# Second attention's output weights by row halves, the first half's products behind the turns

## The chip, the cores and the metric

The kernel runs on one core of one Trainium2 chip. The metric is the device time of one execution in microseconds (us), the median of three runs. The engines are named as in the profile: PE multiplies matrices, DVE and ACT work on vectors, POOL is the fourth compute engine, SP issues the loads of weights.

## The reference, cut to what matters

The program is one long chain: two layers of a first model, then a second model whose first layer holds the attention that is changed. Sixteen heads (eight latent ones, `h` 0 to 7, and eight grouped-query ones, `h` 8 to 15, which share two key heads) attend from 512 positions to 768 (256 of a context, 512 of the stream), and the joined heads (1024 columns) go through one output matrix of 1024 by 1024.

```python
def block_attention(q, k, v):            # per block of 128 queries
    s = einsum('bqhgd,bkhd->bhgqk', qblk, k) * scale
    p = softmax(s, axis=-1)
    return einsum('bhgqk,bkhe->bqhge', p, v)

o_lat = concatenate([
    block_attention(lat[0], k_mla, v_mla).reshape(B, S, 512),     # latent heads
    block_attention(lat[3], k_gqa, v_gqa).reshape(B, S, 512)],    # grouped-query heads
    axis=-1) @ w_out                                              # 1024 x 1024
x = x + g1 * o_lat
x = x + g2 * sq_relu_mlp(modulate(x, norm2_g, sh2, sc2), mlp_w1, mlp_w2)
```

So the first 512 rows of `w_out` meet the latent heads only, and the last 512 rows the grouped-query heads only.

## The kernel before, in words

Each engine has a program of its own, written out by hand in order; an engine executes its program in that order, and `wait_ge` holds it until another engine has signalled. The stream lies in SBUF as eight tiles `Hs[:, k, :]` of 128 rows by 512 positions. Products are made from numbers split into a high and a low half of fewer bits: `three` issues three matmuls (high by high, low by high, high by low) for one product, with stationary tiles of 128 by 128 and 512 columns moving.

**Weights.** `loads` is the plan of weight loads, in the order in which SP issues them, each 128 by 2048 (1 MB). A load lands in one of two buffers `raw`. ACT copies it to a high half `wh` (`w_hi`), DVE subtracts that from the raw data into a low half `wl` (`w_lo`); there are three places of `wh` and `wl`. Both helpers work one load ahead: `w_hi(tag)` converts whatever of the plan is not yet converted, up to the load behind `tag`. A place is free when the load three earlier has been used; a raw buffer is free when the load two earlier has its low half.

**The rounds.** The attention goes over 64 blocks (`BLOCKS2`: a pair of heads, then four query blocks of both). The loop in `second_attention` takes two blocks a pass; a pass with `i` is called round `i` here (`i` = 0, 2, ..., 62). Rounds up to 30 turn and sum latent heads, rounds 32 to 62 grouped-query heads. In round `i` PE issues: the scores of blocks `i+2` and `i+3` (`b_scores`, PSUM banks 0 to 3, which wait for the exponentials of `i` and `i+1`); the turn of block `i` (`b_turn`: six transposes of the weights of 128 by 128, four into one bank and two into another, drawn by `take` from banks 4 to 6); the values of blocks `i-2` and `i-1` (`b_values`, into bank 7); the turn of block `i+1`; and, while heads are still to be made, parts of the next pair's keys and queries (`built`).

DVE issues in a round: two reciprocals and two scalings (`weights`, which release the turns of `i` and `i+1`), every fourth round a low half of a finished tile of outputs (`om_low`), the maxima of blocks `i+2` and `i+3` (`maximum`), and the copies out of the second turn bank (`out`). ACT issues: the copy out of the first turn bank of block `i` (`b_out`), the two exponentials (`b_exp`), `b_out` of block `i+1`, and every fourth round the high half of a tile of outputs (`om_hi`). In grouped-query rounds the second bank of odd blocks is copied by ACT, that of even ones by DVE.

**The output weights.** Four loads `aw` hold all 1024 rows and 256 columns each. PE begins tile 0 of the output in round 62 (`first_out`) where no further scores are left, in pieces between the last turns and values; behind the values come the remaining pieces and tiles 1 to 7, each eight products (24 matmuls). DVE adds each finished tile times its gate to `Hs` (`add_h`, signal `h_aw`), ACT and DVE make the next norm's operands and squares from it (`stream`, `early_low`), and PE goes on with `shift_products` and the first product of the feed-forward part.

Of the kernel before, what the change touches and what calls it, by code (L numbers as in the profile page):

```python
# [128 lines left out]
def loads():  # L129
# [4 lines left out]
    def load(tag, done, *pieces, split=True):  # L134
        p = max(x[2] for x in pieces)
        n = sum(x[-1] for x in pieces)
        out.append((tag, pieces, p, n, split, done))

    def piece(name, l, r0, kt, c0, nc, p=128):
        return (name, l, p, r0, kt, c0, nc, kt * nc)  # L140
# [10 lines left out]
    for l in range(2):  # L151
# [10 lines left out]
        for f in range(12):  # L162
            br, j = divmod(f, 4)
# [23 lines left out]
    for h in range(8):  # L187
        both = [piece(B, 0, 128 * k, 1, 128 * (h + x), 64) for k in range(2) for x in range(2)]
        load(("hd", h), ("sum", ("hq", h)), piece("a_w_q_b_2", 0, 0, 3, 96 * h, 96), *(both if h % 2 == 0 else ()))
    for j in range(4):  # L190
        load(("aw", j), ("sum", ("aw", 2 * j + 1)), piece("a_w_out_2", 0, 0, 8, 256 * j, 256))
    mlp(2, 0, "mlp_w1_2", "mlp_w2_2")

    for j in range(12):
# [173 lines left out]
def rest_made(i):  # L368

    return ("b_ev", (i, 1)) if BLOCKS2[i][0] >= 8 and i % 2 else ("b_ed", i)  # L370
# [9 lines left out]
def build(nc, aps, bufs, ctx, plan, offset):  # L380
# [25 lines left out]
    def ps(key, n=512, p=128, o=0):  # L406
        b = book.bank[key] if book.counted else 0
        return PS[0:p, 512 * b + o:512 * b + o + n]
# [18 lines left out]
    def U(k):  # L427
        return (UH[:, k, :], UL[:, k, :])
# [17 lines left out]
    def pair(tag, o, n=128):  # L446
        if tag == ("cs",):
            return FB[:, CS + o:CS + o + n], FB[:, CS + 2048 + o:CS + 2048 + o + n]
        if tag == ("ct",):
            return HB[:, o:o + n], HB[:, 2048 + o:2048 + o + n]  # L450
        i = index[tag]
        a = (place[i] % PLACES) * RAWN + o
        return (wh[0:plan[i][2], a:a + n], wl[0:plan[i][2], a:a + n])
# [118 lines left out]
    def tensor_program(p):  # L572
# [3 lines left out]
        def take(key, *frees, of=range(8), held=False):  # L576
            b = next(x for x in spare if x in of)
            spare.remove(b)
            if not held:
                spare.append(b)  # L580
            for e in freed[b]:
                p.wait_ge(*e)
            freed[b] = frees
            book.bank[key] = b
            return b
# [6 lines left out]
        def three(out, pair_w, pair_x, start, stop):  # L592
            (a, b), (x, y) = pair_w, pair_x
            p.matmul(out, a, x, start, False)
            p.matmul(out, a, y, False, False)
            return p.matmul(out, b, x, False, stop)

        def group(key, out, items):
            n = len(items)
            for i, (w, x, made) in enumerate(items):  # L600
                for e in made:
                    p.wait_ge(*e)
                three(out, w, x, i == 0, i == n - 1)
            p.then_inc("sum", key)
# [357 lines left out]
        def second_attention():  # L962
# [179 lines left out]
            def b_turn(i):  # L1142
                for x in range(2):
                    key = ("bt", i, x)
                    take(key, ("b_ev", i) if x == 0 else rest_made(i), of=range(4, 7))
                    p.wait_ge("b_p", i)
                    for k in range((4, 2)[x]):
                        a = 768 * (i % 3) + 512 * x + 128 * k
                        p.transpose(ps(key, 128, o=128 * k), PB[:, a:a + 128], ident)
                    p.then_inc("sum", key)  # L1150
# [26 lines left out]
                    for x, part in SPREAD[q]:  # L1177
                        head(h + x, part)

            def first_out(k0, k1):  # L1180

                key = ("aw", 0)
                if k0 == 0:
                    p.wait_ge("w_lo", ("aw", 0))
                    take(key, ("h_aw", 0), of=(0,))
                for k in range(k0, k1):
                    p.wait_ge("om_lo", k)
                    three(ps(key), pair(("aw", 0), 256 * k), U(k), k == 0, k == 7)
                if k1 == 8:
                    p.then_inc("sum", key)  # L1190

            b_scores(0, 1)
# [1 line left out]
            for i in range(0, 64, 2):  # L1194
                if i + 2 < 64:
                    b_scores(i + 2, i + 3)
                else:
                    first_out(0, 2)
                b_turn(i)
                if i:  # L1200
                    b_values(i - 2, i - 1)
                b_turn(i + 1)
                if i + 2 < 64:
                    built(i + 2)
            first_out(2, 4)
            b_values(62, 63)
            first_out(4, 8)
            for j in range(4):
                p.wait_ge("w_lo", ("aw", j))
                for m in range(1 if j == 0 else 0, 2):  # L1210
                    key = ("aw", 2 * j + m)
                    take(key, ("h_aw", 2 * j + m))
                    group(key, ps(key), [(pair(("aw", j), 256 * k + 128 * m), U(k), [("om_lo", k)]) for k in range(8)])

        def hyena():
            low, high = range(4), range(4, 8)
# [115 lines left out]
    def scalar_program(a):  # L1332
# [354 lines left out]
        def second_attention():  # L1687
# [143 lines left out]
            for i in range(0, 64, 2):  # L1831
                b_out(i)
                if i + 2 < 64:
                    b_exp(i + 2)
                    b_exp(i + 3)
                b_out(i + 1)
                if i:
                    om_hi(i - 1)
                if i + 2 < 64:
                    built(i + 2)  # L1840
            om_hi(63)
            for j in range(4):
                w_hi(("aw", j))
                for k in (2 * j, 2 * j + 1):
                    stream(7, k)

        def om_hi(i):
            h, q = BLOCKS2[i]
# [114 lines left out]
        for l in range(2):  # L1963
            a.wait_ge("sum", ("lam", l))
            x = XS[:, 16 + 6 * l:22 + 6 * l]
# [21 lines left out]
    def vector_program(v):  # L1987
# [505 lines left out]
        def second_attention():  # L2493
# [133 lines left out]
            def out(i):  # L2627
# [4 lines left out]
                    v.wait_ge("sum", ("bv", i - 4))  # L2632
                v.tensor_copy(fa(PT + 768 * (i % 4) + 512, 256), ps(("bt", i, 1), 256)).then_inc("b_ed", i)

            def om_low(i):
                h, q = BLOCKS2[i]
                if h % 2 and q == 3:
                    v.wait_ge("om_hi", h // 2)
                    v.tensor_tensor(UL[:, h // 2, :], ps(("bo2", h // 2)), UH[:, h // 2, :].bitcast(F32), SUB).then_inc("om_lo", h // 2)
# [9 lines left out]
            for i in range(0, 64, 2):  # L2649
                weights(i)  # L2650
                weights(i + 1)
                if i > 2:
                    om_low(i - 3)
                if i + 2 < 64:
                    maximum(i + 2)
                    maximum(i + 3)
                built(i)
                out(i)
                out(i + 1)
            om_low(63)  # L2660
            for j in range(4):
                w_lo(("aw", j))
                for k in (2 * j, 2 * j + 1):
                    v.wait_ge("sum", ("aw", k))
                    v.wait_ge("h_pl", (1, k))
                    add_h("h_aw", k, ps(("aw", k)), k, MOD[:, 0, 16 + k, 0:1])
                    if k:
                        early_low(7, k - 1)
            early_low(7, 7)

        def hyena():
# [136 lines left out]
        for l in range(2):  # L2808
            q, k = at[("lam_q1", l)], at[("lam_k1", l)]
# [352 lines left out]
```

## Time and profile before

| | us |
|---|---|
| three runs, median (lowest to highest) | 3221.11 (3220.85 to 3222.41) |
| the profiled execution | 3219.1 |
| its span in the trace | 3217.3 |
| PE busy in the span | 3147.4 |
| DVE busy | 1985.5 |
| ACT busy | 1224.9 |
| rounds 34 to 60, from the first score to the first output product | 69.99 |
| output products behind the last values | 40.98 |

A profile of one execution lists every instruction with its start and duration. The end of a matmul is modelled, so a run of matmuls is measured from the start of one to the start of the next. "Idle" in front of a row is the time in which its engine did nothing, with the engine and tile that ended it. A wait counts only on the engine that holds up the others at that place.

### The profile page before, as it was taken

What the parts mean: (1) busy time and instruction counts of PE and PEld (TensorE: products, weight loads), DVE (VectorE), ACT (ScalarE), POOL (GpSimd) and SP (SyncE); (2) the same over time, 40 slices, a digit from 0 to 9 for tenths busy, and PEclk for the clock granted to TensorE, in tenths of its full rate; (3) what the DMA queues carried; (4) which work ended last, traced back from release to release, by engine and by line L of the source; (5) the groups of instructions that cost most, each with busy time, mean ns of one, the idle gap of its engine ahead of it and who ended that gap; (6) DMA issues with size and microseconds to landing.
All of it is one profiled execution on the core that took longest, in us unless ns stands there. A gap on an engine that the chain in (4) does not pass through costs nothing.

```text
span 3217.3 us, 36433 instructions
## 1 busy us (share of the span) xinstructions
PE 3147.4 (98%) x14951; PEld 2553.0 (79%) x14951; DVE 1985.5 (62%) x2667; ACT 1224.9 (38%) x1644; POOL 590.2 (18%) x461
## 2 busy tenths in 40 slices
PE   9999999999999999999999999999999999999998
PEld 6877788888887777888888766777888788878886
DVE  7555657656665566677656568665565589863433
ACT  4234442233433334422244355543343443342222
POOL 1000000000100010799951000002333001000000
PEclk9999999999999999999999999999999999999999
DMA  3222233454222223355432000022334222222221
GB/s 124 82 93 80 87 141 144 161 205 165 101 86 79 83 95 104 140 198 194 161 114 79 31 25 27 27 99 102 128 113 149 105 105 79 105 84 100 92 104 66
DMA packets 55621, 342.40 MB, mean 106 GB/s; under 512 B 5984, under 2 KB 7840, under 8 KB 18208
## 3 DMA queue, kind: packets, MB, share of 16 engines
q1 hardware_dynamic: 54080, 337.46, 29.2%
q8 instruction: 118, 1.93, 0.2%
q10 hardware_dynamic: 1376, 2.62, 0.2%
q14 instruction: 47, 0.39, 0.0%
HBM read 327.47 MB, written 12.58 MB: 106 GB/s over the span
## 4 chain that ended last, share of the span: by engine, by line
PE 76%; POOL 10%; DVE 9%; ACT 3%; issue 2%; DMA 0%; DVEq 0%; ACTq 0%; POOLq 0%
PE PS L264 75%; POOL FA L273 10%; DVE wl L273 1%; ACT PB L270 1%; DVE UL L273 1%; PE PS L267 1%; DVE FA L281 1%; DVE SC L273 1%; DVE PB L273 1%; DVE SC L281 1%; DVE PS L273 1%; ACT UH L270 1%; ACT wh L270 1%; DVE ST L293 0%; ACT FA L270 0%
## 5 line engine op out<-in xcount | busy, mean ns | idle before, releaser
L264 PE MATMUL PS<-UH,wh 128*128 128x512 f32 (+1 forms) x2104 | 831.0, 395 | 7.4 <-DVE wl L273 3.6
L264 PE MATMUL PS<-UL,wh 128*128 128x512 f32 (+1 forms) x2104 | 817.2, 388 | 0.0
L264 PE MATMUL PS<-UH,wl 128*128 128x512 f32 (+1 forms) x2104 | 817.1, 388 | 0.0
L273 DVE TENSOR_TENSOR wl<-raw,wh 128x2048 fp32r<-128x2048 f32 (+2 forms) x255 | 560.1, 2198 | 402.1 <-ACT wh L270 402.0
L264 PE MATMUL PS<-RH,wh 128*128 128x512 f32 (+2 forms) x1640 | 648.0, 395 | 15.1 <-DVE RL L281 5.7
L264 PE MATMUL PS<-RH,wl 128*128 128x512 f32 (+2 forms) x1640 | 640.8, 391 | 0.0
L264 PE MATMUL PS<-RL,wh 128*128 128x512 f32 (+2 forms) x1640 | 640.7, 391 | 0.0
L270 ACT ACTIVATE wh<-raw 128x2048 fp32r<-128x2048 f32 (+2 forms) x255 | 452.6, 1780 | 242.0 <-DMA raw<-in_wall 180.0
L264 PEld LDWEIGHTS PS<-UH,wh 128*128 128x128 f32 x2104 | 395.8, 188 | 113.2 <-issue 17.7
L264 PEld LDWEIGHTS PS<-UH,wl 128*128 128x128 f32 x2104 | 395.9, 188 | 82.7
L264 PEld LDWEIGHTS PS<-UL,wh 128*128 128x128 f32 x2104 | 396.0, 188 | 82.2 <-issue 3.8
L273 POOL TENSOR_TENSOR PB<-PB,SC 128x512 f32<-128x512 f32 x94 | 161.5, 1718 | 1294.8 <-ACT SC L270 1292.2
L264 PEld LDWEIGHTS PS<-RH,wh 128*128 128x128 f32 (+1 forms) x1640 | 309.6, 189 | 88.2 <-issue 11.3
L264 PEld LDWEIGHTS PS<-RL,wh 128*128 128x128 f32 (+1 forms) x1640 | 309.9, 189 | 65.2 <-issue 1.7
L264 PEld LDWEIGHTS PS<-RH,wl 128*128 128x128 f32 (+1 forms) x1640 | 309.3, 189 | 65.9
L273 POOL TENSOR_TENSOR FA<-FA 128x256 f32<-128x256 f32 (+3 forms) x286 | 327.2, 1144 | 165.9 <-PE PS L264 144.2
L270 ACT ACTIVATE SC<-PS 128x512 f32<-128x512 f32 (+3 forms) x146 | 81.6, 559 | 315.0 <-PE PS L264 248.3
L270 ACT ACTIVATE SC<-SC 128x512 f32<-128x512 f32 x96 | 60.6, 632 | 337.1 <-DVE SC L281 272.9
L270 ACT ACTIVATE FA<-PS 128x512 f32<-128x512 f32 (+5 forms) x175 | 93.8, 556 | 209.6 <-PE PS L264 105.6
L281 DVE SCALAR_TENSOR_TENSOR FA<-FA 128x1024 f32<-128x1024 f32 (+2 forms) x116 | 158.6, 1367 | 7.3
L281 DVE SCALAR_TENSOR_TENSOR Hs<-PS,MOD,Hs 128x512 f32<-128x512 f32 x80 | 59.4, 748 | 159.5 <-PE PS L264 159.5
L273 DVE TENSOR_TENSOR UL<-SC,UH 128x512 fp32r<-128x512 f32 x112 | 87.7, 783 | 110.6 <-ACT UH L270 110.4
(215 smaller groups left out, 3167.3 us busy)
## 6 DMA issues: line engine op xcount, KB each, us to landing
raw<-in_wall SPq DMA_DIRECT2D x224, 1024.0 KB, 4.8
FA<-in_wmod SPq DMA_DIRECT2D x48, 1024.0 KB, 4.9
raw<-in_wall SPq DMA_DIRECT2D x29, 512.0 KB, 3.6
kspec<-FA SPq DMA_DIRECT2D x8, 1024.0 KB, 7.0
FA<-kspec SPq DMA_DIRECT2D x8, 1024.0 KB, 6.8
PB<-in_window SPq DMA_DIRECT2D x16, 256.0 KB, 4.6
Hs<-in_xT ACTq DMA_DIRECT2D x4, 512.0 KB, 8.1
FA<-in_w SPq DMA_DIRECT2D x4, 512.0 KB, 5.7
```

The costliest lines, as they stand in the source:

```text
L264: return self.put(self.eng and self.eng.matmul(out, w, x, start=start, stop=stop, skip_group_check=True))
L267: return self.put(self.eng and self.eng.transpose(out, in_, ident))
L270: return self.put(self.eng and self.eng.activation(out, in_, func, **kw))
L273: return self.put(self.eng and self.eng.tensor_tensor(out, a, b, op))
L281: return self.put(self.eng and self.eng.scalar_tensor_tensor(out=out, in0=a, scalar=s, in1=b, op0=op0, op1=op1, **kw))
```

## The change

The four loads `aw` (all rows, 256 columns) become two loads `al` (rows 0 to 511, 512 columns each) and two loads `ah` (rows 512 to 1023). Their number and size stay: four of 1 MB. The products of the first half, `low_out(m)` for the eight output tiles, go into rounds 34 to 60 behind the second turn: six matmuls a round, two rounds for a tile; tile 7 goes where `first_out` was, in round 62 and in front of the last values. They accumulate in bank 6, so the turns keep banks 4 and 5 from block 32 on. DVE adds each finished tile to the stream inside the rounds (38, 42, ..., 62, in front of `out(i)`, and once behind the loop) with signal `h_al`, which also frees bank 6 for the next tile. Behind the last values, `high_out(m)` has four products a tile instead of eight, and DVE adds these in a second step. The conversions of `al` 1 and of `ah` 0 come at the end of rounds 22 and 26 on ACT and DVE; `al` 0 is converted where `aw` 0 was, and `ah` 1 and the first feed-forward load behind the rounds.

```diff
--- before.py
+++ after.py
@@ -187,8 +187,10 @@
     for h in range(8):
         both = [piece(B, 0, 128 * k, 1, 128 * (h + x), 64) for k in range(2) for x in range(2)]
         load(("hd", h), ("sum", ("hq", h)), piece("a_w_q_b_2", 0, 0, 3, 96 * h, 96), *(both if h % 2 == 0 else ()))
-    for j in range(4):
-        load(("aw", j), ("sum", ("aw", 2 * j + 1)), piece("a_w_out_2", 0, 0, 8, 256 * j, 256))
+    for j in range(2):
+        load(("al", j), ("sum", ("al", 4 * j + 3)), piece("a_w_out_2", 0, 0, 4, 512 * j, 512))
+    for j in range(2):
+        load(("ah", j), ("sum", ("aw", 4 * j + 3)), piece("a_w_out_2", 0, 512, 4, 512 * j, 512))
     mlp(2, 0, "mlp_w1_2", "mlp_w2_2")
 
     for j in range(12):
@@ -1142,7 +1144,7 @@
             def b_turn(i):
                 for x in range(2):
                     key = ("bt", i, x)
-                    take(key, ("b_ev", i) if x == 0 else rest_made(i), of=range(4, 7))
+                    take(key, ("b_ev", i) if x == 0 else rest_made(i), of=range(4, 7 if i < 32 else 6))
                     p.wait_ge("b_p", i)
                     for k in range((4, 2)[x]):
                         a = 768 * (i % 3) + 512 * x + 128 * k
@@ -1177,16 +1179,28 @@
                     for x, part in SPREAD[q]:
                         head(h + x, part)
 
-            def first_out(k0, k1):
-
-                key = ("aw", 0)
-                if k0 == 0:
-                    p.wait_ge("w_lo", ("aw", 0))
-                    take(key, ("h_aw", 0), of=(0,))
-                for k in range(k0, k1):
+            def low_out(m, *ks):
+
+                key = ("al", m)
+                if ks[0] == 0:
+                    p.wait_ge("w_lo", ("al", m // 4))
+                    take(key, ("h_al", m), of=(6,))
+                for k in ks:
                     p.wait_ge("om_lo", k)
-                    three(ps(key), pair(("aw", 0), 256 * k), U(k), k == 0, k == 7)
-                if k1 == 8:
+                    three(ps(key), pair(("al", m // 4), 512 * k + 128 * (m % 4)), U(k), k == 0, k == 3)
+                if ks[-1] == 3:
+                    p.then_inc("sum", key)
+
+            def high_out(m, *ks):
+
+                key = ("aw", m)
+                if ks[0] == 4:
+                    p.wait_ge("w_lo", ("ah", m // 4))
+                    take(key, ("h_aw", m))
+                for k in ks:
+                    p.wait_ge("om_lo", k)
+                    three(ps(key), pair(("ah", m // 4), 512 * (k - 4) + 128 * (m % 4)), U(k), k == 4, k == 7)
+                if ks[-1] == 7:
                     p.then_inc("sum", key)
 
             b_scores(0, 1)
@@ -1195,22 +1209,23 @@
                 if i + 2 < 64:
                     b_scores(i + 2, i + 3)
                 else:
-                    first_out(0, 2)
+                    low_out(7, 0, 1)
                 b_turn(i)
                 if i:
                     b_values(i - 2, i - 1)
                 b_turn(i + 1)
                 if i + 2 < 64:
                     built(i + 2)
-            first_out(2, 4)
+                if 34 <= i < 62:
+                    low_out((i - 34) // 4, *((2, 3) if i % 4 == 0 else (0, 1)))
+            low_out(7, 2, 3)
             b_values(62, 63)
-            first_out(4, 8)
-            for j in range(4):
-                p.wait_ge("w_lo", ("aw", j))
-                for m in range(1 if j == 0 else 0, 2):
-                    key = ("aw", 2 * j + m)
-                    take(key, ("h_aw", 2 * j + m))
-                    group(key, ps(key), [(pair(("aw", j), 256 * k + 128 * m), U(k), [("om_lo", k)]) for k in range(8)])
+            for m in range(2):
+                high_out(m, 4, 5, 6)
+            for m in range(2):
+                high_out(m, 7)
+            for m in range(2, 8):
+                high_out(m, 4, 5, 6, 7)
 
         def hyena():
             low, high = range(4), range(4, 8)
@@ -1838,11 +1853,13 @@
                     om_hi(i - 1)
                 if i + 2 < 64:
                     built(i + 2)
+                if i in (22, 26):
+                    w_hi(("al", (i - 22) // 4))
             om_hi(63)
-            for j in range(4):
-                w_hi(("aw", j))
-                for k in (2 * j, 2 * j + 1):
-                    stream(7, k)
+            for k in range(8):
+                if k % 4 == 0:
+                    w_hi(("ah", k // 4))
+                stream(7, k)
 
         def om_hi(i):
             h, q = BLOCKS2[i]
@@ -2632,6 +2649,11 @@
                     v.wait_ge("sum", ("bv", i - 4))
                 v.tensor_copy(fa(PT + 768 * (i % 4) + 512, 256), ps(("bt", i, 1), 256)).then_inc("b_ed", i)
 
+            def low_out(m):
+                v.wait_ge("sum", ("al", m))
+                v.wait_ge("h_pl", (1, m))
+                add_h("h_al", m, ps(("al", m)), m, MOD[:, 0, 16 + m, 0:1])
+
             def om_low(i):
                 h, q = BLOCKS2[i]
                 if h % 2 and q == 3:
@@ -2655,17 +2677,22 @@
                     maximum(i + 2)
                     maximum(i + 3)
                 built(i)
+                if i >= 38 and i % 4 == 2:
+                    low_out((i - 38) // 4)
                 out(i)
                 out(i + 1)
+                if i in (22, 26):
+                    w_lo(("al", (i - 22) // 4))
+            low_out(7)
             om_low(63)
-            for j in range(4):
-                w_lo(("aw", j))
-                for k in (2 * j, 2 * j + 1):
-                    v.wait_ge("sum", ("aw", k))
-                    v.wait_ge("h_pl", (1, k))
-                    add_h("h_aw", k, ps(("aw", k)), k, MOD[:, 0, 16 + k, 0:1])
-                    if k:
-                        early_low(7, k - 1)
+            for k in range(8):
+                if k % 4 == 0:
+                    w_lo(("ah", k // 4))
+                v.wait_ge("sum", ("aw", k))
+                v.wait_ge("h_al", k)
+                add_h("h_aw", k, ps(("aw", k)), k, MOD[:, 0, 16 + k, 0:1])
+                if k:
+                    early_low(7, k - 1)
             early_low(7, 7)
 
         def hyena():
```

SP's rows and POOL's stand in the same order before and now.

PE, one grouped-query round. `PS<-CO,PB` are transposes of a turn, `PS<-FA 64x128` values, `PS<-FA 128x512` scores, `PS<-UH,wh` and its like output products. Before, from the first turn to the next scores:

```order
L267 MATMUL PS<-CO,PB 128x128 [waits s_b_p,s_b_ed]
L267 MATMUL PS<-CO,PB 128x128 x3
L267 MATMUL PS<-CO,PB 128x128 [waits s_b_ev]
L267 MATMUL PS<-CO,PB 128x128
L264 MATMUL PS<-FA 64x128 [waits s_b_ev]
L264 MATMUL PS<-FA 64x128 x11
L267 MATMUL PS<-CO,PB 128x128 [waits s_b_p]
L267 MATMUL PS<-CO,PB 128x128 x3
L267 MATMUL PS<-CO,PB 128x128 [waits s_b_ev]
L267 MATMUL PS<-CO,PB 128x128
L264 MATMUL PS<-FA 128x512 [waits s_b_exp]
```

The same engine now, from the values to the next scores, in a round that begins an output tile:

```order
L266 MATMUL PS<-FA 64x128 x12
L269 MATMUL PS<-CO,PB 128x128 [waits s_b_p,s_b_ev]
L269 MATMUL PS<-CO,PB 128x128 x3
L269 MATMUL PS<-CO,PB 128x128 [waits s_b_ed]
L269 MATMUL PS<-CO,PB 128x128
L266 MATMUL PS<-UH,wh 128x512 [waits s_h_al]
L266 MATMUL PS<-UL,wh 128x512
L266 MATMUL PS<-UH,wl 128x512
L266 MATMUL PS<-UH,wh 128x512
L266 MATMUL PS<-UL,wh 128x512
L266 MATMUL PS<-UH,wl 128x512
L266 MATMUL PS<-FA 128x512 [waits s_b_exp]
```

Six products stand between the second turn and the scores, and the second part of that turn waits for DVE's copy of the block just before it (`s_b_ed`), where it waited for an older copy.

DVE in a grouped-query round, before, from the maxima to the next weights (`TENSOR_REDUCE` is a maximum, `COPY` is `out(i)`, the rows on `PB` are `weights`):

```order
L293 TENSOR_REDUCE ST<-PS 128x1 [waits s_sum] x2
L278 TENSOR_SCALAR ST<-ST,MOD 128x1 [waits s_dve_step]
L293 TENSOR_REDUCE ST<-PS 128x1 [waits s_sum]
L277 TENSOR_SCALAR ST<-ST,MOD 128x1 [waits s_dve_step]
L284 COPY FA<-PS 128x256 [waits s_sum]
L290 RECIPROCAL ST<-ST 128x1 [waits s_b_exp]
L277 TENSOR_SCALAR PB<-PB,ST 128x768 [waits s_dve_step]
```

Now, in round 38:

```order
L295 TENSOR_REDUCE ST<-PS 128x1 [waits s_sum] x2
L280 TENSOR_SCALAR ST<-ST,MOD 128x1 [waits s_dve_step]
L295 TENSOR_REDUCE ST<-PS 128x1 [waits s_sum]
L279 TENSOR_SCALAR ST<-ST,MOD 128x1 [waits s_dve_step]
L283 SCALAR_TENSOR_TENSOR Hs<-PS,MOD,Hs 128x512
L286 COPY FA<-PS 128x256 [waits s_sum]
L292 RECIPROCAL ST<-ST 128x1 [waits s_b_exp]
```

The add to the stream stands between the maxima and the copy for which the turn waits.

DVE at the end of round 22, before (the copies are `out(22)` and `out(23)`):

```order
L277 TENSOR_SCALAR ST<-ST,MOD 128x1 [waits s_dve_step]
L284 COPY FA<-PS 128x256 [waits s_sum] x2
L290 RECIPROCAL ST<-ST 128x1 [waits s_b_exp]
L277 TENSOR_SCALAR PB<-PB,ST 128x768 [waits s_dve_step]
L290 RECIPROCAL ST<-ST 128x1 [waits s_b_exp]
```

Now:

```order
L279 TENSOR_SCALAR ST<-ST,MOD 128x1 [waits s_dve_step]
L286 COPY FA<-PS 128x256 [waits s_sum] x2
L275 TENSOR_TENSOR wl<-raw,wh 128x2048 [waits s_w_hi]
L292 RECIPROCAL ST<-ST 128x1 [waits s_b_exp]
L279 TENSOR_SCALAR PB<-PB,ST 128x768 [waits s_dve_step]
```

A conversion of a whole load stands in front of the next round's weights, and waits for ACT's half of it.

## Rows read from the trace of the kernel before

**Rows 1.** The page, part 1: busy time, share of the span, instructions.
```profile
PE 3147.4 (98%) x14951; PEld 2553.0 (79%) x14951; DVE 1985.5 (62%) x2667; ACT 1224.9 (38%) x1644; POOL 590.2 (18%) x461
```

**Rows 2.** Busy time by stretch: PE, PEld, DVE, ACT, POOL, PEclk, DMA share, GB/s.
```profile
1988.71:2058.70 69.99, 64.60 (x616) 46.74 (x617) 60.56 (x144) 48.57 (x101) 0.00 (x0) 1.00 0.01 2
2066.02:2107.00 40.98, 40.98 (x183) 33.90 (x181) 18.72 (x18) 16.54 (x19) 7.78 (x6) 1.00 0.30 104
```

**Rows 3.** Timeline of PE, rounds 34 and 38: start, duration, operation, idle before.
```profile
1988.71 1.56 PE L264 MATMUL PS<-FA 64*128 64x512 f32 x8 [0.24 <-ACT PB L270]
...
1999.03 1.56 PE L264 MATMUL PS<-FA 64*128 64x512 f32 x8 [0.24 <-ACT PB L270]
2000.52 0.87 PE L267 MATMUL PS<-CO,PB 128*128 128x128 f32 x6
2001.32 1.53 PE L264 MATMUL PS<-FA 128*64 128x128 f32 x24
2002.78 0.87 PE L267 MATMUL PS<-CO,PB 128*128 128x128 f32 x6
2003.89 1.56 PE L264 MATMUL PS<-FA 64*128 64x512 f32 x8 [0.24 <-ACT PB L270]
```

**Rows 4.** Timeline of PE, rounds 60 and 62 and the output products.
```profile
2058.07 0.87 PE L267 MATMUL PS<-CO,PB 128*128 128x128 f32 x6
2058.70 0.48 PE L264 MATMUL PS<-UH,wh 128*128 128x512 f32 x1
...
2060.18 0.81 PE L267 MATMUL PS<-CO,PB 128*128 128x128 f32 x6
...
2066.02 0.50 PE L264 MATMUL PS<-UH,wh 128*128 128x512 f32 x1
...
2107.00 0.17 PE L264 MATMUL PS<-SH,wh 128*128 128x2 f32 x1
```

**Rows 5.** Timeline of DVE: round 38's first maximum and copy, the last output add.
```profile
2000.15 1.02 DVE L293 TENSOR_REDUCE ST<-PS 128x1 f32<-128x512 f32 x2 [0.42 <-PE PS L264]
...
2002.52 0.41 DVE L284 COPY FA<-PS 128x256 f32<-128x256 f32 x1
...
2107.20 0.75 DVE L281 SCALAR_TENSOR_TENSOR Hs<-PS,MOD,Hs 128x512 f32<-128x512 f32 x1 [3.40 <-PE PS L264]
```

**Rows 6.** Timeline of PE, rounds 24 and 26 (latent heads): scores, turn, next scores.
```profile
1960.61 2.82 PE L264 MATMUL PS<-UHP,ULP 96*128 96x512 f32 x8 [0.24 <-ACT PB L270]
1963.27 0.82 PE L267 MATMUL PS<-CO,PB 128*128 128x128 f32 x6
...
1966.59 2.82 PE L264 MATMUL PS<-UHP,ULP 96*128 96x512 f32 x8 [0.24 <-ACT PB L270]
```

**Rows 7.** Timeline of DVE: conversion of `aw` 0, then round 24's first weights and maximum.
```profile
1945.01 2.28 DVE L273 TENSOR_TENSOR wl<-raw,wh 128x2048 fp32r<-128x2048 f32 x1
...
1960.75 0.15 DVE L290 RECIPROCAL ST<-ST 128x1 f32<-128x1 f32 x1
...
1962.20 0.95 DVE L293 TENSOR_REDUCE ST<-PS 128x1 f32<-128x768 f32 x1
```

**Rows 8.** Timeline of ACT: the high half of `aw` 0, the last copy of round 22.
```profile
1937.78 1.94 ACT L270 ACTIVATE wh<-raw 128x2048 fp32r<-128x2048 f32 x1
...
1960.35 0.60 ACT L270 ACTIVATE FA<-PS 128x512 f32<-128x512 f32 x1
```

**Rows 9.** Timeline of PE, round 18, in which DVE converts `aw` 0: its two waits.
```profile
1944.35 0.44 PE L267 MATMUL PS<-CO,PB 128*128 128x128 f32 x2 [1.46 <-DVE SC L273]
...
1947.68 1.10 PE L264 MATMUL PS<-ULP,CO 96*96 96x512 f32 x2 [0.62 <-DVE FA L284]
```

**Rows 10.** PE's gap of 2.05 us behind the attention, and the granted clock around it.
```profile
2128.00 0.47 PE L264 MATMUL PS<-RH,wh 128*128 128x512 f32 x1 [2.05 <-DVE RL L281]
```

**Rows 11.** Busy time by stretch around that gap, columns as in rows 2.
```profile
2125.00:2130.00 5.00, 2.95 (x11) 2.08 (x10) 4.63 (x7) 2.11 (x3) 0.00 (x0) 0.88 0.88 360
2130.00:2135.00 5.00, 5.00 (x19) 3.99 (x18) 4.69 (x8) 2.36 (x4) 0.00 (x0) 0.78 0.00 0
```

## The prediction, made before the changed kernel ran

> **What bounds the kernel now.** The page comes first: PE is busy for 98% of the span [rows 1], so a change pays only where PE really waits, or where its work can go into such waits. Next I split the stretch that the change touches, by busy time. Rounds 34 to 60 take 69.99 us, with PE busy for 64.60; the output products behind the last values take 40.98 us, with PE busy throughout and DVE and ACT under half [rows 2]. The change moves PE work from the second stretch into the first. So the question is how much room PE has in a round, and the timeline answers it, read from start to start because the ends are modelled.
>
> In round 38 the scores start at 1999.03, the first turn 1.49 later, the values 0.80 after that, the second turn 1.46 later, the next scores 1.11 later [rows 3]. Where something that need not wait follows a turn, it starts 0.63 after the turn does (the first output product, 2058.07 to 2058.70) [rows 4]. So PE needs 1.49 + 0.80 + 1.46 + 0.63 = 4.38 us of a round that lasts 4.86, and has 0.48 us of room. What fills the rest is a loop through three engines: DVE finds the maxima of the new scores, ACT takes the exponentials, and only then may PE overwrite the banks. The scores wait for ACT, the maxima wait for the scores [rows 3, 5]. From the first maximum (2000.15) to the scores that it releases (2003.89) are 3.74 us.
>
> **The change, part by part.** The sum is made against the profiled execution's own 3219.1 us, which is 2.0 under the median of the runs.
>
> *Taken away behind the rounds.* From 2066.02 to 2107.00 stand 180 output products, so 0.228 us each [rows 4]. Of the 192, 84 move into rounds 34 to 60 and 12 stay at the places of the 12 that already stood between the last turns and values. 84 x 0.228 = 19.1 us come off this stretch. That DVE now adds each tile here every 2.7 us, not every 5.5, costs nothing as long as DVE keeps up: an add of 0.75 and a subtraction like it for eight tiles, with two conversions of 2.28 left of four, are 16.6 us of the 21.9 that remain [rows 5, 7]. If that cover were gone, a tile late at the end would cost 1 to 2 us, since the shift products and the norm follow. SP's and POOL's orders don't change, the number and size of loads neither, and the transfer engines are idle in the rounds, at 0.01 [rows 2]; what moves of the loads costs nothing.
>
> *Put into the rounds.* Six products behind a second turn take 1.48 us to the start of what follows (2058.70 to 2060.18) [rows 4]. A round then needs 4.38 + 1.48 = 5.86 us of PE, more than the loop's 4.86, so PE becomes the bound of these rounds, also of every fourth one, which is longer today because of `om_low`. Fourteen rounds: 14 x 5.86 = 82.0 against 69.99 today [rows 2], **+12.0**. Of 19.1 us of products only 7.1 go into waits. Bounds: 9.5 if a product costs no more than 0.228 even next to transposes, 13 if the change of operand costs 0.1 more a round.
>
> *DVE's add in front of the copy.* Today the copy for which the second turn's bank will wait starts 3.49 us after the scores and ends at 3.90; the second part of the second turn, two thirds into its 0.63, is due at 3.75 + 0.42 = 4.17 [rows 3, 5]. With two turn banks left it waits for this copy, but not in plain rounds, by 0.27 us. In rounds 38, 42, ..., 58 the add of 0.75 stands ahead of the copy, which ends at 4.65: a wait of 0.48, six times, **+2.9** (0 to 4.5). Queued behind it on PE are that round's six products and the next scores, which no longer have room to spare.
>
> *The wait for the last tile.* In round 62 tile 7 needs bank 6, and so the add of tile 6, whose last product PE has only just issued: 0.20 from the end of the products to the add (2107.00, 2107.20) and 0.75 for it [rows 4, 5], **+1.0** (0.5 to 1.3). The last turns and values are queued behind.
>
> *The two conversions.* Four conversions of output weights today: one in round 18, the others behind the rounds, where they lie beside dense products. Now two stand at the ends of rounds 22 and 26, where DVE is in the loop. After its copy at 1960.35 ACT begins the high half about 0.48 later, 1960.83, and ends at 1962.77 [rows 8]; it had nothing to do there. DVE can start only then, and its next instruction follows 2.2 later, at 1965.0; before, the weights of block 24 began at 1960.75 [rows 7]. DVE's whole chain slips by 4.25 us. Two things wait for it. The turn of block 24, today at 1963.27 [rows 6], waits for its weights, 0.8 after 1965.0: 2.5 us of idle PE. And the maxima slip from 1962.20 [rows 7] to 1966.45; with the 3.74 from the first maximum to the scores released, round 26 starts at 1970.2, not 1966.59 [rows 6]: 3.6 us. Nothing gives it back, as the later rounds are held by the same loop. A gap of that length also lowers PE's clock: after 2.05 us of idle PE [rows 10] the granted clock falls from 2.4 to 1.2 GHz for some 3.4 us (0.88 and 0.78 as means over two stretches of 5 us, so 1.7 us of PE lost) [rows 11]; a gap of 1.46 [rows 9] stood there without a fall that the rounds show. Here most of the slow stretch falls on values and a turn that have 1.3 us of room before the delayed scores, so I take 0.2 more. Two conversions: 2 x 3.8 = **+7.6**. Bounds: 0.62 each, the wait on DVE's copy behind the conversion in round 18 [rows 9], where ACT's half came a round earlier; 5.3 each, if all of the slow clock's 1.7 comes on top.
>
> The sum: -19.1 + 12.0 + 2.9 + 1.0 + 7.6 = **+4.4 us**: 3223.5 for the profiled execution, 3225.5 for the median. A measurement of this kernel can tell some 0.2%, 6.4 us, from no change; so the forecast is no difference that can be measured, on the slow side of it.
>
> **The rivals.**
>
> *Slower, by the clock.* As above, but the slow stretch after each of the two gaps falls on the scores of rounds 26 and 28 and so on the loop: 5.3 us a conversion, sum -19.1 + 12.0 + 2.9 + 1.0 + 10.6 = +7.4, 3228.5. It decides if the clock falls late enough that the scores run at 1.2 GHz. For it: the fall came 0.8 us after the gap's end, not in the gap. Against it: 3.4 us later it was over, and the scores come 4.
>
> *Slower, by the turn banks.* With two banks the second turn may wait in all fourteen rounds, not in six. In plain rounds the margin is 0.27 us, in which the signal's own time isn't counted. If the maxima start 0.75 later than today after the scores, the eight others pay 0.48 too, +3.8, together +8.2, 3229.3. Against it: DVE is idle for 0.42 before its maximum [rows 5] and in longer rounds for more. The Trainium skill (Perfetto Trace Analysis, Optimizing Tensor Performance) has independent groups rotate through different banks, so that one is emptied while the next is filled; the change takes a third of the turns' banks away, which speaks for this rival; no row of before shows turns on two banks.
>
> *Faster or level, by more room in the rounds.* If starts hide waits, PE has more room than 0.48. By weight loads, PE is busy for 46.74 of 69.99 us in the rounds and for 33.90 of 40.98 in the dense stretch [rows 2]: 0.67 against 0.83. If the rounds could be packed to 0.83, their own loads and those of 84 products (15.7 us at the dense stretch's 0.187 a load) would take 75.5 us, +5.5 instead of +12.0: sum -2.1, 3219.0. With conversions at their lower bound as well (1.2 instead of 7.6) it is -8.5, 3212.6. This is the measure that the Trainium skill (Perfetto Trace Analysis, Identifying the Most-Contended Engine) prefers to matmul busy time for the room that PE has; here the two differ, 0.92 busy in the rounds by matmuls against 0.67. Against it: the rounds' rows are short, transposes and pairs on half the array, and their starts repeat to 0.01 us whether or not a wait follows.
>
> That the change does not do what it says is out: the order of instructions shows the products in the rounds and the conversions where they were put.
>
> **How the numbers follow.** The forecast, 3225.5: 0.45. The clock, 3228.5: 0.22. The banks, 3229.3: 0.13. More room, 3219.0: 0.13; with cheap conversions too, 3212.6: 0.07. Slower by over 0.2% is the clock and the banks, 0.35; faster by over 0.2% is the last, 0.07; the rest, 0.58, is within. The range leaves out that last case below and lets the banks and dear products come together above: 3217 to 3232.
>
> **What would show it.** Right: rounds 34 to 60 of some 85 us, with scores 5.9 apart that follow the products without idle time, and 0.5 more in every second round; a wait of 1 us for DVE before the first product of round 62; rounds 22 and 26 of 9.5 us each with a turn that waits 2.5 us for DVE; 22 us from the last values to the shift products. Wrong: rounds that stay near 5 us (more room), turns that wait in plain rounds (banks), scores after the conversions that take twice their 2.65 (clock), or a norm behind the output products that comes late since DVE can't keep up with tiles of 2.7 us.

## The result, and the profile after

The changed kernel takes 3226.36 us (median of 20 runs, 3223.89 to 3230.62); beside it, in the same comparison, the kernel before takes 3221.07 (20 runs, 3219.41 to 3223.09). The ratio is 1.0016, with a 95% interval of 1.0010 to 1.0022, or 3.2 to 7.1 us. The median was forecast at 3225.5 in a range of 3217 to 3232, as no difference of over 0.2%; the ratio lies within that, with the interval's upper end just outside. The interval leaves out 1: the slowdown is small, but it was measured. The profiled execution took 3223.9 us (span 3222.1) against 3219.1, where 3223.5 was forecast.

The stretch that the change touches runs from the scores of round 22 to the first shift product. It took 152.37 us before (1954.63 to 2107.00) and takes 158.53 now (1956.57 to 2115.10): +6.16. By terms of the prediction:

| term | forecast, us | in the trace, us |
|---|---|---|
| products taken off the tail | -19.1 | 40.98 to 21.93: -19.05 |
| rounds 34 to 60, to the first product of round 62 | 12.0 + 2.9 + 1.0 = +15.9 | 69.99 to 87.40: +17.41 |
| two conversions, rounds 22 to 32 | +7.6 | 34.08 to 41.86: +7.78 |
| round 62 itself | 0 | 7.32 to 7.34: +0.02 |
| sum | +4.4 | +6.16 |

The page of the changed kernel, its line of busy times (us, share of the span, instructions of each engine), beside [rows 1]:

```profile
PE 3148.3 (98%) x14951; PEld 2548.2 (79%) x14951; DVE 1990.5 (62%) x2675; ACT 1225.0 (38%) x1644; POOL 591.6 (18%) x461
```

Nothing in it tells where 5 us went; totals of busy time can't, for work that changes its place. The windows of the same kernel by stage do: rounds 22 to 32, then rounds 34 to 60 with the wait for tile 6, then the tail. Columns are the stretch, its length, busy time (and count) of PE, PEld, DVE, ACT and POOL, PE's granted clock, the share of the transfer engines and GB/s.

```profile
1956.57:1998.43 41.86, 34.15 (x264) 24.15 (x265) 32.16 (x68) 22.93 (x40) 0.00 (x0) 0.96 0.14 51
1998.43:2085.83 87.40, 84.98 (x700) 59.77 (x701) 66.00 (x153) 49.19 (x104) 0.00 (x0) 1.00 0.01 1
2093.17:2115.10 21.93, 21.93 (x98) 18.12 (x97) 14.91 (x16) 12.74 (x17) 6.24 (x5) 1.00 0.27 98
```

In the second row PE is busy for 84.98 of 87.40 us where it was 64.60 of 69.99 [rows 2]: the rounds are full. The third is half as long as before, PE still without a gap, and DVE keeps up with tiles of 2.7 us: its last add starts 0.21 after the first shift product (2115.31), much as before, where it was 0.20 [rows 4, 5].

**Rounds.** PE's timeline after: start, duration, operation, shapes, count, and in brackets the idle time ahead with its releaser. Rounds 36 and 38, and the first product of round 62:

```profile
2004.76 1.56 PE L266 MATMUL PS<-FA 64*128 64x512 f32 x8
...
2008.52 0.88 PE L269 MATMUL PS<-CO,PB 128*128 128x128 f32 x6
2009.15 0.48 PE L266 MATMUL PS<-UH,wh 128*128 128x512 f32 x1
2009.47 0.40 PE L266 MATMUL PS<-UL,wh 128*128 128x512 f32 x1
...
2010.39 0.40 PE L266 MATMUL PS<-UH,wl 128*128 128x512 f32 x1
2010.72 1.56 PE L266 MATMUL PS<-FA 64*128 64x512 f32 x8
...
2014.47 0.66 PE L269 MATMUL PS<-CO,PB 128*128 128x128 f32 x4
2015.37 0.44 PE L269 MATMUL PS<-CO,PB 128*128 128x128 f32 x2 [0.24 <-DVE FA L286]
...
2017.13 1.56 PE L266 MATMUL PS<-FA 64*128 64x512 f32 x8
...
2085.83 0.50 PE L266 MATMUL PS<-UH,wh 128*128 128x512 f32 x1 [0.84 <-DVE Hs L283]
```

Round 36 lasts 5.96 us (2004.76 to 2010.72) with no idle row: scores follow the last product, and no turn waits. Round 38 lasts 6.41, the 0.45 more being its second turn's second part, which waits for DVE's copy (`out(38)`). On DVE in round 38 the add stands in front of that copy:

```profile
2014.24 0.74 DVE L283 SCALAR_TENSOR_TENSOR Hs<-PS,MOD,Hs 128x512 f32<-128x512 f32 x1
2014.90 0.41 DVE L286 COPY FA<-PS 128x256 f32<-128x256 f32 x1
```

**Conversions.** PE after, rounds 24 to 28 (`PS<-UHP,ULP` are latent scores):

```profile
1962.56 2.82 PE L266 MATMUL PS<-UHP,ULP 96*128 96x512 f32 x8 [0.24 <-ACT PB L272]
1967.89 0.85 PE L269 MATMUL PS<-CO,PB 128*128 128x128 f32 x6 [2.52 <-DVE PB L279]
...
1971.97 2.82 PE L266 MATMUL PS<-UHP,ULP 96*128 96x512 f32 x8 [0.96 <-ACT PB L272]
...
1977.95 2.82 PE L266 MATMUL PS<-UHP,ULP 96*128 96x512 f32 x8 [0.24 <-ACT PB L272]
1983.29 1.25 PE L269 MATMUL PS<-CO,PB 128*128 128x128 f32 x6 [2.52 <-DVE PB L279]
1984.47 2.75 PE L266 MATMUL PS<-FA 128*64 128x128 f32 x24
...
1987.95 1.56 PE L266 MATMUL PS<-FA 64*128 64x512 f32 x8
```

And DVE after, at the end of round 22, waiting 1.95 us for ACT's high half before its own 2.29, up to the first maximum of round 24:

```profile
1962.35 0.42 DVE L286 COPY FA<-PS 128x256 f32<-128x256 f32 x1 [1.39 <-PE PS L269]
1964.73 2.29 DVE L275 TENSOR_TENSOR wl<-raw,wh 128x2048 fp32r<-128x2048 f32 x1 [1.95 <-ACT wh L272]
1966.94 0.16 DVE L292 RECIPROCAL ST<-ST 128x1 f32<-128x1 f32 x1
...
1968.39 0.95 DVE L295 TENSOR_REDUCE ST<-PS 128x1 f32<-128x768 f32 x1
```

Round 24 lasts 9.41 us (1962.56 to 1971.97) and round 28 10.00 (1977.95 to 1987.95), against 5.98 before. The turn idles 2.52 in both, but only behind the second gap does the clock fall: values of 1.53 us take 2.75. The windows of after, the same columns, the first row with the first gap, the others with the second and behind it:

```profile
1965.00:1970.00 5.00, 2.48 (x32) 1.93 (x30) 4.89 (x8) 0.97 (x2) 0.00 (x0) 1.00 0.35 111
1980.00:1985.00 5.00, 2.48 (x15) 1.60 (x15) 4.76 (x8) 0.69 (x2) 0.00 (x0) 0.86 0.28 82
1985.00:1990.00 5.00, 5.00 (x41) 3.78 (x38) 3.26 (x9) 2.76 (x5) 0.00 (x0) 0.80 0.32 131
```

The same view gives 1.00 for all of 1960 to 1980.

### The profile page after: what moved, and what is told of

It is laid out like the page before. It is cut to its first block, busy times and chain, and to the rows that moved or that the text cites. A ratio compares the mean times of both kernels' runs of the same rounds, so it can differ in the third digit from the quotient of the medians.

```text
span 3222.1 us, 36458 instructions
## 1 busy us (share of the span) xinstructions
PE 3148.3 (98%) x14951; PEld 2548.2 (79%) x14951; DVE 1990.5 (62%) x2675; ACT 1225.0 (38%) x1644; POOL 591.6 (18%) x461
## 4 chain that ended last, share of the span: by engine, by line
PE 75%; POOL 10%; DVE 10%; ACT 3%; issue 2%; DMA 0%; DVEq 0%; ACTq 0%; POOLq 0%
PE PS L266 74%; POOL FA L275 10%; DVE wl L275 1%; PE PS L269 1%; DVE UL L275 1%; DVE FA L283 1%; DVE SC L275 1%; DVE SC L283 1%; DVE ST L295 1%; DVE PB L275 1%; ACT wh L272 1%; DVE PS L275 1%; ACT UH L272 1%; ACT SC L272 0%; DVE UL L283 0%
## 5 line engine op out<-in xcount | busy, mean ns | idle before, releaser
L266 PE MATMUL PS<-RH,wh 128*128 128x512 f32 (+2 forms) x1640 | 646.5, 394 | 15.9 <-DVE wl L275 6.2
```

The source lines that it names most:

```text
L266: return self.put(self.eng and self.eng.matmul(out, w, x, start=start, stop=stop, skip_group_check=True))
```

## The experiments

The theory was the prediction's sum: conversions cost 7.6 because DVE and PE's turn wait for them, and the rounds become full, so that products beyond the room of 0.48 us are paid in full. Against it stood cheap conversions, turn banks as the limit, and room hidden in the rounds.

**The conversions alone.** The kernel before, with two of its conversions moved to where the changed kernel has them, and nothing else:

```diff
 ACT, at the end of a round
+                if i in (22, 26):
+                    w_hi(("aw", (i - 22) // 4))
 DVE, behind out(i + 1)
+                if i in (22, 26):
+                    w_lo(("aw", (i - 22) // 4))
```

> The kernel before, with two of its four conversions of output weights (aw 1 and aw 2) brought forward to the ends of rounds 22 and 26, and nothing else of the change. My theory (DVE's conversion stands in the loop of maxima, exponentials and scores): the turns of blocks 24 and 28 wait 2.5 us each for DVE's weights, the next scores start 3.4 to 4.0 us late each, nothing is given back later, the stretch behind the rounds keeps its 41 us: +7 to +8 us, 3228 to 3229. Rival (the conversions have little to do with it, since the output products hide them or DVE is idle enough; the loss lies in the rounds with products): at most 0.6 us each, about 3222.

It took 3229.19 us (9 runs) against 3222.46 of the kernel before on that chip: 1.0022, interval 1.0012 to 1.0031. The stretch grew by 7.75 us, all of it in rounds 22 to 32. Two rows of PE, and the window from round 34 to the shift products:

```profile
1968.15 0.85 PE L267 MATMUL PS<-CO,PB 128*128 128x128 f32 x6 [2.52 <-DVE PB L277]
...
1972.22 2.82 PE L264 MATMUL PS<-UHP,ULP 96*128 96x512 f32 x8 [0.96 <-ACT PB L270]
```

```profile
1998.67:2116.95 118.28, 112.89 (x869) 86.61 (x869) 76.33 (x163) 64.07 (x124) 7.76 (x6) 1.00 0.06 19
```

The waits are those of the changed kernel to the hundredth, and 118.28 us behind them are what the kernel before takes (1988.71 to 2107.00, 118.29): conversions taken out of the tail gave nothing back there. So conversions at these places are not cheap.

**The conversions at better places.** The changed kernel, with ACT's half a round earlier, in ACT's own idle time, and DVE's half in the 1.4 us in which DVE waits between its two copies:

```diff
 ACT
-                if i in (22, 26):
-                    w_hi(("al", (i - 22) // 4))
+                if i in (20, 24):
+                    w_hi(("al", (i - 20) // 4))
 DVE
                 out(i)
-                out(i + 1)
                 if i in (22, 26):
                     w_lo(("al", (i - 22) // 4))
+                out(i + 1)
```

> The changed kernel, with ACT's half of the two conversions one round earlier (ends of rounds 20 and 24) and DVE's half between its two copies of rounds 22 and 26, where DVE waits 1.4 us for PE anyway. My theory: DVE's chain slips by 0.8 to 1.2 us instead of 4.2, of which ACT's place in the loop hides nearly all: the turns of blocks 24 and 28 no longer wait, the scores behind come at most 0.4 us late, no gap lets the clock fall; 7 us less than the changed kernel, about 3219. Rival (a conversion costs its own DVE time wherever it stands in a round): 2.2 us each remain, about 3223.

3221.6 us (11 runs), ratio to before 0.9996 (0.9987 to 1.0005), so 0.9 us under the kernel before on that chip. The 3219 that was expected was missed, but the stretch, 1.28 us shorter than before (151.09), lies within the interval. Rounds 22 to 32 last 34.43 us, so 7.43 of the 7.78 are gone. On DVE the low half follows the first copy at once, without a wait for ACT, where DVE would have waited for PE before the second copy:

```profile
1962.32 0.41 DVE L286 COPY FA<-PS 128x256 f32<-128x256 f32 x1
1962.65 2.28 DVE L275 TENSOR_TENSOR wl<-raw,wh 128x2048 fp32r<-128x2048 f32 x1
1964.85 0.42 DVE L286 COPY FA<-PS 128x256 f32<-128x256 f32 x1
```

No latent turn waits any more; round 24 lasts 5.98 instead of 9.41, and round 28 6.32 instead of 10.00. What was dear was the place and the order, with DVE's chain waiting for ACT, not the 2.3 us of work. The two halves were moved together, so what each move gave alone isn't shown. The 0.35 that is left for two is even under the prediction's lower bound of 0.62 each, which came from a round where ACT's half stood a round earlier too [rows 9].

**The adds out of the copy's way.** The changed kernel, with DVE's add ahead of the maxima, where DVE has an idle moment, and tile 7 in bank 0, so that it needn't wait for tile 6:

```diff
 PE, low_out
-                    take(key, ("h_al", m), of=(6,))
+                    take(key, ("h_al", m), of=(6 if m < 7 else 0,))
 DVE
+                if i >= 38 and i % 4 == 2:
+                    low_out((i - 38) // 4)
                 maximum(i + 2) ...
-                if i >= 38 and i % 4 == 2:
-                    low_out((i - 38) // 4)
                 out(i)
```

> The changed kernel, with DVE's add of a finished tile ahead of the maxima, where DVE waits for the scores, instead of between maxima and copy; and tile 7's first half in bank 0, so that it needn't wait for tile 6's add. My theory: all rounds from 36 on last 5.96 us, the second turn waits nowhere, round 62 begins without a wait: 2.7 + 1.0 us less than the changed kernel, about 3222.6. Rival (two banks for the turns are too few, and the add is not the cause): the second turn still waits 0.2 us or more for DVE's copy in these rounds, and the time stays at 3226.

From round 34 to the shift products it takes 112.75 us (2001.53 to 2114.28) against the changed kernel's 116.67 (1998.43 to 2115.10): -3.92. That is 2.7 for the six copies, 1.0 for tile 7 and some 0.01 in each plain round. Round 34, where `om_low` stands ahead of the maxima, still has its wait and lasts 6.32 (2001.53 to 2007.85); the rounds behind it last 5.93 to 5.97 without any. PE in rounds 34 and 36:

```profile
2006.10 0.44 PE L269 MATMUL PS<-CO,PB 128*128 128x128 f32 x2 [0.15 <-DVE FA L286]
...
2007.85 1.56 PE L266 MATMUL PS<-FA 64*128 64x512 f32 x8
2009.35 0.87 PE L269 MATMUL PS<-CO,PB 128*128 128x128 f32 x6
2010.15 1.53 PE L266 MATMUL PS<-FA 128*64 128x128 f32 x24
2011.61 0.88 PE L269 MATMUL PS<-CO,PB 128*128 128x128 f32 x6
```

So two banks for the turns cost 0.37 in one round and nothing in the plain ones; the add in front of the copy cost 2.7. The time doesn't show it: 3226.9 us (11 runs), where 3222.6 was expected and the rival said 3226. The ratio is 1.0011 (1.0002 to 1.0020), or 0.6 to 6.4 us; the 2.24 us by which the stretch (154.61) is longer than before lies within it, and so do the 5.3 of the changed kernel. The rounds decide against the rival; the time decides nothing. The next experiment measures the same edit again.

**Both moves.** The edits of the last two together.

> Both of the two edits together. My theory: the gains add up, as they lie in different rounds: 3226.4 - 7 - 3.7 = about 3215.5, 5 to 6 us under the kernel before. Rival (one edit's gain is taken back by the other's waits, or behind the rounds by DVE): 3219 or more.

3217.63 us (11 runs) against 3222.46, ratio 0.9984 (0.9975 to 0.9993): 4.8 us faster, where 5 to 6 were expected. The stretch is 147.23 us, 5.14 under the kernel before and 11.3 under the changed one. Beside the kernel with moved conversions alone, on the same chip, it is 4.0 us faster by the medians, and its stretch is 3.86 shorter: the 3.9 of the adds, here in the time too. Rounds 36 to 58 now have no idle row, and their window (columns as above) is

```profile
1995.68:2067.12 71.44, 71.44 (x601) 51.25 (x600) 56.19 (x129) 41.53 (x87) 0.00 (x0) 1.00 0.01 1
```

Repeated on another chip the same kernel took 3218.3 (10 runs) against 3221.62, ratio 0.9990 (0.9980 to 0.9999): 3.3 us faster, less than the 4 to 6 that were expected, with the expected stretch (147.22):

> The version with both edits once more, timed again. My theory: the same stretch 147.2 us, 5.1 under the kernel before; time again 4 to 6 us under the kernel before on the same chip. Rival (its lead was the luck of few clock falls): level with the kernel before.

**Two products a round.** To see whether rounds hide products: both moves, and tiles 0 to 6 with the high-by-high matmul alone, two a round, not six. The two corrections of these tiles are left out.

```diff
-                    three(ps(key), pair(("al", m // 4), 512 * k + 128 * (m % 4)), U(k), k == 0, k == 3)
+                    if m < 7:
+                        p.matmul(ps(key), pair(("al", m // 4), 512 * k + 128 * (m % 4))[0], U(k)[0], k == 0, k == 3)
+                    else:
+                        three(ps(key), pair(("al", m // 4), 512 * k + 128 * (m % 4)), U(k), k == 0, k == 3)
```

> The version with both edits, but with two matmuls a round behind the second turn instead of six: of tiles 0 to 6 the first half's two corrections by low halves are left out, so the output is less exact and 56 of 84 matmuls are not done. Read by its rounds. My theory (a grouped-query round has a fixed room on PE, and every matmul beyond it costs its 0.228 us): with six the round is 5.95; four fewer give 5.95 - 0.91 = 5.04, just above the loop's 4.87, with no idle PE before the scores. Rival (the price is not the matmuls but the switch between kinds of operands, or the turns' two banks): rounds stay at 5.5 or more.

One execution, 3210.24 us. PE, the scores of rounds 38, 40 and 42, and a wait in round 42:

```profile
2004.67 1.56 PE L266 MATMUL PS<-FA 64*128 64x512 f32 x8
...
2009.70 1.56 PE L266 MATMUL PS<-FA 64*128 64x512 f32 x8
...
2014.73 1.56 PE L266 MATMUL PS<-FA 64*128 64x512 f32 x8
...
2019.80 0.44 PE L269 MATMUL PS<-CO,PB 128*128 128x128 f32 x2 [0.66 <-DVE FA L286]
```

Rounds without `om_low` last 5.03 us, 0.92 less than the 5.95 with six: 0.23 for each of four products, the price in the tail. Nothing of a product is hidden in a full round. Two products still make the round longer than the 4.86 of before: to PE's own 4.38 come 0.46 for the two and about 0.2 for the change of operand, since the second product starts 0.32 after the first (2009.15 to 2009.47 in the changed kernel) and the scores 0.33 after the last (2010.39 to 2010.72), where a product behind a product takes 0.23. Not foreseen: rounds 42, 50 and 58 stay near 5.95. There `om_low` and the add both stand ahead of the maxima, the copy comes late, and a short round has no slack to cover it.

**Both kernels once more.** Since profiles of one kernel differ outside the stretch:

> The changed kernel once more, for a second profile of it. My theory of the spread of its times (PE's clock falls after some of a dozen gaps all over the kernel, not in each execution after the same ones, and each fall costs up to 1.7 us): from the scores of round 22 to the shift products again 158.5 us, give or take one fall, while the stretches in front and behind, whose code is that of the kernel before, differ between profiles by 2 to 5 us with the number of falls. Rival (the code after the change is slower by itself): stretches in front and behind the same as in the first profile.

> The kernel before once more, for a second profile of it. My theory: from the scores of round 22 to the shift products again 152.4 us to within 0.3, as no gap there is long enough to let the clock fall; any difference of the whole lies in the number of falls elsewhere. Rival (the rounds' own time varies from run to run): that stretch differs by 1 us or more.

The stretch repeats: 158.49 us in the changed kernel (1957.71 to 2116.20) and 152.41 in the kernel before (1956.67 to 2109.08), +6.08. The whole does not. The changed kernel took 3228.07 here and 3223.9 in its first profile; the kernel before took 3221.15 and 3219.1. Outside the stretch the changed kernel's two profiles differ by 4.2 us, as expected. In the second profile of the changed kernel too the clock falls behind the second conversion's gap and not behind the first, as it does with the conversions alone and with moved adds. These are all four profiles that have the two gaps.

## Why the prediction was right

**The tail**, -19.1, was read exactly. Dense products cost the same before and after, and DVE had the room that the sum gave it.

**The rounds**, +12.0, came out 1.4 too low. From the start of the last product to the scores are 0.33 us (2010.39 to 2010.72), where about 0.23 was taken; 0.1 in fourteen rounds. That is the change of operand, which the prediction had as its upper bound (0.1 more a round; fourteen of these make 13.4, not the 13 that stands there). Its lower bound of 9.5 doesn't follow from its figures either: 14 x (4.38 + 6 x 0.228) less 69.99 is 10.5. A second small miss is round 34, 6.33 us long: `om_low` stands ahead of the maxima there and the turn waits for DVE's copy, together 0.37 more than a plain round, where the prediction had no wait.

**The add ahead of the copy**, +2.9, measures 6 x 0.45 = 2.7, and **the wait for the last tile**, +1.0, measures 1.0 (2.48 us from the first product behind round 60's last turn to the first of round 62, in place of 1.48, with 0.84 of idle time for DVE). Moving the add and giving tile 7 a bank of its own took both away, each at its own place, so these are causes that were shown.

**The conversions**, +7.6, measure 7.78, by parts that differ a little. A conversion without a fall of the clock costs 3.43 (9.41 less 5.98), where 3.6 was worked out: DVE's slip came as foreseen (4.24 us at the first maximum, against 4.25), but from the first maximum to the scores that it releases are 3.58 us here (1968.39 to 1971.97), not the 3.74 taken from round 38, a round of another kind. The long rounds are 24 and 28, as in the prediction's sum; its list of signs names 22 and 26, at whose ends the conversions stand. The clock was priced at 0.2 for each of two falls; there was one, for 0.9: 0.59 in its own round, where the slow values and turn take up all the slack and the scores follow the turn with no wait left, and 0.32 in the next, where DVE's copy of that late turn holds back the weights and the maxima. 2 x 3.43 + 0.9 = 7.8. The mechanism was right; the clock's price was twice too low in all, and over four times too low for one fall.

**The rivals.** *The banks* fell: plain rounds have no waiting turn, and with the add moved, none but round 34's does. The Trainium skill (Perfetto Trace Analysis, Optimizing Tensor Performance) has independent groups rotate through different banks; here two were as good as three but for the 0.37 us of round 34. *More room* fell: with both moves, rounds 36 to 58, in which PE has no idle row, show 51.25 of 71.44 us of weight loads, 0.72, little more than the unfilled rounds of before (0.67), and with four products fewer they are shorter by the full price of four. The Trainium skill (Perfetto Trace Analysis, Identifying the Most-Contended Engine) judges TensorE's headroom by that share, beside a measure of its arithmetic; the trace disagrees on the share in these rounds, whose short transposes and half-array pairs don't reach the dense stretch's 0.83. The starts, from one operation to the next, told the room: 0.48 us. *The clock* came halfway, in one of two gaps and then on values and a turn, not on the scores.

**How close the sum is.** The stretch was forecast at +4.4 and took +6.16, 1.8 more. That the profiled execution came within 0.4 us of its forecast is luck: in code that is the same in both kernels, it lost 1.9 us ahead of the stretch and won 3.3 behind it; in the changed kernel's second profile the part behind takes 1110.1 us, where the kernel before takes 1110.3 and the first profile 1107.0. The prediction also took 6.4 us for the least difference that can be told; with 20 runs of each kernel a difference of 5.3 was told.

## What to carry to other kernels

Room for moved work in a software pipeline is the loop's length less the sum of PE's steps from start to start; only that much is hidden here, and all beyond it was paid at the price that it had elsewhere, with 0.2 us a round for the change of operand on top. Here it was 0.48 us of 1.57 a round, so the placement of what comes along decided the sign: two conversions and six adds in the path of DVE's loop and a tile waiting for its bank cost 11.5 us (7.8, 2.7 and 1.0); with the same instructions in waits that DVE and ACT already had, ACT's half a round ahead of DVE's, and the tile in another bank, 0.35 was left. Before moving products, list what each engine does between the wait and the signal on which the loop hangs, and keep the additions out of that piece.

## What the runs showed of the hardware that was not expected

Which gaps are followed by 1.2 GHz is not the same in every execution of one program. Two gaps of 2.52 us with the same operations next to them, 15.4 us apart, had none behind the first and one behind the second, in four profiles. The kernel before shows granted clocks under 1 around 2585 and 2845 us in its first profile (0.66 over 5 us) and not in its second; the changed one around 2120 in its second and not in its first:

```profile
2120.00:2125.00 5.00, 5.00 (x16) 3.95 (x15) 2.53 (x3) 1.51 (x2) 0.00 (x0) 0.66 0.24 67
2120.00:2125.00 5.00, 5.00 (x32) 4.42 (x31) 1.85 (x4) 0.54 (x2) 0.00 (x0) 1.00 0.50 157
```

The first row is the second profile, the second row the first. This fall comes behind the shift products, 32 matmuls of two columns without idle time: there the engine had no gap before the fall. Of the ten profiles nine have a fall at that place. Times go with the clock, though not one for one: the 20 runs of the changed kernel take 3223.9 to 3227.0 us where the mean clock is 0.993 or 0.994 and 3228.5 to 3230.6 where it is 0.991, but the two profiled executions of the kernel before both have 0.993 and differ by 2.0 us. A change of 5 us in this kernel is no larger than that spread; the stretch between two instructions, which repeats to 0.1 us, told it from one execution of each kernel, where the total of one execution could not. What decides on a fall stays open.
